# Prompt attention of a two-layer hybrid trunk: score tiles in two-bank pairs, masks moved from TensorE to GpSimd

## The edit

Score tiles of both groups (or of two key tiles of one group) stand side by side in two banks, and one exponential covers 128x1024. There are two such pairs of banks and eight SBUF buffers of 1024. Compressed and window scores, the diagonal tile of the chosen blocks and all chosen tiles of the first four query tiles contract over 64 rows, group 0 in rows 0 to 63 and group 1 in rows 64 to 127. The mask matmuls and their tables are gone; GpSimd zeroes the masked exponentials in place (`affine_select`, 128x1024, four units a query tile), and the values wait for it. Window and chosen sums share one pair of banks, the output product has one bank for both halves, and compressed sums, both transposes and the sample rows share one more. The order of all engines in the stage comes from one list, made by slot plans. GpSimd's sample work is cut into pieces behind the masks. Query loads are one of 128 rows, and two of 64 rows from the fifth query tile on.

```diff
-    e.dma_start(out=P.TRI4[:], in_=D['c_tri4']).then_inc(c.s, c.dma())
-    e.dma_start(out=P.TRIU4[:], in_=D['c_triu4']).then_inc(c.s, c.dma())
-    e.dma_start(out=P.CMREL4[:], in_=D['c_cmrel4']).then_inc(c.s, c.dma())
-    e.dma_start(out=P.SHIFT[:], in_=D['c_shift']).then_inc(c.s, c.dma())
...
+def pool_c_mask(e, P, l, u):
+
+    z = P.pool_c2
+    qt = u[0]
+    i = C_AT[u]
+    rows = min(127, 8 * qt + 7) if u[1] == 'c' else 128
+    pt = P.PT[i % NPT][0:rows, :].rearrange("p (h q) -> p h q", q=128)
+    e.wait_ge(P.act_c2.s, P.act_c2.at((l, 'exp') + u))
+    if u[1] == 'c':
+        e.affine_select(pt, pt, pattern=[[0, 8], [1, 128]], compare_op=ALU.is_ge, fill=0.0, base=128 * qt - 31,
+                        channel_multiplier=-16).then_inc(z.s, z.up((l, 'mask') + u))
+    elif u[1] == 'w' and u[2] == qt - 2:
+        e.affine_select(pt, pt, pattern=[[0, 8], [-1, 128]], compare_op=ALU.is_ge, fill=0.0, base=-1,
+                        channel_multiplier=1).then_inc(z.s, z.up((l, 'mask') + u))
+    else:
+        e.affine_select(pt, pt, pattern=[[0, 8], [1, 128]], compare_op=ALU.is_ge, fill=0.0, base=0,
+                        channel_multiplier=-1).then_inc(z.s, z.up((l, 'mask') + u))
+
+
+def pool_phase_c(e, P, l):
+    for u in C_RING:
+        if not c_masked(u):
+            continue
+        pool_c_mask(e, P, l, u)
+        if u[1] == 's':
+            pool_sample_step(e, P, l, u[0])
+
+
+def pool_sample_step(e, P, l, qt):
...
+    if qt == ROWS_AT - 1:
...
+    elif qt == ROWS_AT + 2:
+        pool_gather(e, P, l, 0, 1)
...
-C_ORDER = [u for qt in range(-1, NT + 1) for u in c_step(qt)]
-C_RING = [u for u in C_ORDER if u[1] != 'y']
-C_BANK = {u: i % 3 for i, u in enumerate(C_RING)}
...
-C_PT = {u: i % 6 for i, u in enumerate(C_EXPS)}
...
+NPT = 8
+def c_scores(qt):
+
+    out = [(qt + 1, 'c')] if qt + 1 < NT else []
+    if qt < 0:
+        return out
+    out += [(qt, 'w', kt) for kt in (qt, qt - 2, qt - 1) if kt >= 0]
+    out.append((qt, 's', ((0, qt), (1, qt))))
+    if qt < FIRST_CHOICE:
+        return out + [(qt, 's', ((0, kt), (1, kt))) for kt in range(qt)]
+    even = qt // 2 * 2
+    first, second = [[(qt, 's', ((g, kt), (g, kt + 1))) for kt in range(0, even, 2)] for g in range(2)]
+    return out + first + ([(qt, 's', ((0, even), (1, even)))] if even < qt else []) + second
...
+def c_masked(u):
+
+    if u[1] == 's':
+        return u[2][0][1] == u[0]
+    return u[1] == 'c' or u[2] != u[0] - 1
+
+
+def c_values_plan():
+
+    plan, ends, slot, count = [], {}, -1, 0
+    for qt in range(NT):
+        for us, free in ((C_WINDOW[qt], ends.get((qt - 1, 's'), -2) + 2), (C_CHOSEN[qt], None)):
+            if free is None:
+                free = ends[(qt, 'w')] + 2
+            for u in us:
+                at = max(C_AT[u] + (3 if c_masked(u) else 2), free, slot)
+                if at == slot and count == 2:
+                    at += 1
+                count = count + 1 if at == slot else 1
+                slot = at
+                plan.append((at, ('pv', u)))
+            ends[(qt, us[0][1])] = slot
+    return plan, ends
...
+Y_BANK = {(qt, nb): 6 for qt in range(NT) for nb in range(2)}
+Y_BANK[(NT - 1, 0)] = 0
+Y_BANK[(NT - 1, 1)] = 2
...
-    for h in range(2):
-        pr = slice(h * 64, h * 64 + 64)
-        for Q in (P.QZ, P.QA):
-            e.dma_start(out=Q[i][h][pr].rearrange("p a b -> p (a b)"), in_=P.D['qT_d'][pr, qt, :]).then_inc(g.s, g.dma())
-    g.mark((l, qt))
+        e.wait_ge(P.pe_c2.s, P.pe_c2.at((l, 'sc') + c_scores(qt - 3)[-1]))
+    src = P.D['qT_d'][:, qt, :]
+    e.dma_start(out=P.Q[i], in_=src).then_inc(g.s, g.dma((l, qt)))
+    if qt >= FIRST_CHOICE:
...
-        e.matmul(b[0:nv, :], P.KC2[:, 0:nv], P.QZ[qt % 3][g].rearrange("p a b -> p (a b)"), start=True, stop=False)
-        i = e.matmul(b[0:nv, :], P.SHIFT[:, qt, 0:nv], P.CMREL4[:], start=False, stop=True)
...
-        if mask is not None:
-            i = e.matmul(b[:], P.identb[:], mask[:], start=False, stop=True)
...
+    both = P.PP[i % 2]
+    if i >= 2:
+        e.wait_ge(P.act_c2.s, P.act_c2.at((l, 'exp') + C_RING[i - 2]))
     if kind == 'c':
         nv = min(127, 8 * qt + 7)
         if qt == 0:
             e.wait_ge(P.dve_c.s, P.dve_c.at((l, 'vc')))
+        e.wait_ge(P.q_load[qt % 3].s, P.q_load[qt % 3].at((l, qt)))
+        for g in range(2):
+            pr = slice(g * 64, g * 64 + 64)
+            mm = e.matmul(both[0:nv, g * 512:g * 512 + 512], P.KC2[pr, 0:nv], P.Q[qt % 3][pr], start=True, stop=True)
+    elif kind == 'w':
+        keys = slice(u[2] * 128, u[2] * 128 + 128)
+        for g in range(2):
+            pr = slice(g * 64, g * 64 + 64)
+            mm = e.matmul(both[:, g * 512:g * 512 + 512], P.KT2[pr, 1, keys], P.Q[qt % 3][pr], start=True, stop=True)
+    else:
+        free = qt < FIRST_CHOICE or u[2][0][1] == qt
+        if not free:
+            e.wait_ge(P.act_c2.s, P.act_c2.at((l, 'n', qt)))
+            e.wait_ge(P.dve_c2.s, P.dve_c2.at((l, 'n', qt)))
+        for h, (g, kt) in enumerate(u[2]):
+            keys = slice(kt * 128, kt * 128 + 128)
+            if free:
+                pr = slice(g * 64, g * 64 + 64)
+                mm = e.matmul(both[:, h * 512:h * 512 + 512], P.KA[pr, g, keys], P.Q[qt % 3][pr], start=True, stop=True)
+            else:
+                mm = e.matmul(both[:, h * 512:h * 512 + 512], P.KA[:, g, keys], P.QA[qt % 3][g], start=True, stop=True)
+    mm.then_inc(p.s, p.up((l, 'sc') + u))
...
+def pe_c_ready(e, P, l, u):
+
+    if c_masked(u):
+        e.wait_ge(P.pool_c2.s, P.pool_c2.at((l, 'mask') + u))
+    else:
+        e.wait_ge(P.act_c2.s, P.act_c2.at((l, 'exp') + u))
+
+
+def pe_c_values(e, P, l, u):
+
+    p = P.pe_c2
+    qt, kind = u[0], u[1]
+    pt = P.PT[C_AT[u] % NPT]
+    pe_c_ready(e, P, l, u)
+    tiles = u[2] if kind == 's' else ((0, u[2]), (1, u[2]))
+    units = C_CHOSEN[qt] if kind == 's' else C_WINDOW[qt]
+    if u == units[0] and kind == 's':
+        e.wait_ge(P.dve_c2.s, P.dve_c2.at((l, 'accw', qt)))
+    elif u == units[0] and qt > 0:
+        for g in range(2):
+            e.wait_ge(P.dve_c2.s, P.dve_c2.at((l, 'accs', qt - 1, g)))
+    for h, (g, kt) in enumerate(tiles):
+        last = u == (C_LAST[(qt, g)] if kind == 's' else units[-1])
         for h4 in range(4):
+            mm = e.matmul(P.PS[4 + g][:, h4 * 65:(h4 + 1) * 65], pt[:, h * 512 + h4 * 128:h * 512 + h4 * 128 + 128],
+                          P.VX[:, kt, 1 if kind == 'w' else 0, g, :], start=u == units[0] and h4 == 0,
+                          stop=last and h4 == 3 and (h == 1 or tiles[1][0] != g))
+    mm.then_inc(p.s, p.up((l, 'pv') + u))
...
-            e.activation(P.PT[C_PT[u]][0:rows, :], P.PS[C_BANK[u]][0:rows, :], AF.Exp, scale=0.125).then_inc(a.s, a.up((l, 'exp') + u))
+            if i >= NPT:
+                b = C_RING[i - NPT]
+                e.wait_ge(P.pe_c2.s, P.pe_c2.at((l, 'pv') + b + ((1,) if b[1] == 'c' else ())))
+            e.activation(P.PT[i % NPT][0:rows, :], P.PP[i % 2][0:rows, :], AF.Exp, scale=0.125).then_inc(a.s, a.up((l, 'exp') + u))
...
+        P.PP = [es.enter_context(nc.psum_tensor("pp%d" % i, [128, 1024], F32)) for i in range(4)]
+        P.PS = [P.PP[i // 2][:, (i % 2) * 512:(i % 2) * 512 + 512] for i in range(8)]
+        P.PAB = P.PP[2][:].rearrange("p (g x) -> p g x", g=2)
```

More of the change, by code:

```diff
@@ L97, in _consts @@
     c['cs_s'] = np.ascontiguousarray(np.broadcast_to(cs[T][None, :], (NSMP, 32)))
[L98 to L114, removed]
     addc = np.zeros((128, NT, 32), np.float32)
@@ L1509, in pool_sample_rows @@
[L1509 to L1517, removed]
@@ L1546, in pool_sample_rows @@
-    pool_gather(e, P, l, 0, ROW_ONCE)
-    e.wait_ge(P.pe_c2.s, P.pe_c2.at((l, 'sc', NT - 1, 'w', 1, NT - 1)))
-    pool_gather(e, P, l, 0, ROW_ONCE + 1)
+    NHS = P.NHS
+    Q3 = PJ2[0:N, 1280:1792].rearrange("p (h d) -> p h d", d=64)
+    if qt == ROWS_AT - 1:
+        s = P.cast_s
+        e.wait_ge(P.pj_load.s, P.pj_load.at(l))
+        for kc in range(2):
+            e.dma_start(out=P.wpw_s[:, kc, :], in_=D['w_pw'][l, kc * 128:(kc + 1) * 128, :]).then_inc(s.s, s.dma())
+        e.dma_start(out=P.wpl_s, in_=D['wpool_bd'][l]).then_inc(s.s, s.dma(l))
+        e.memset(P.QPAD[0:N], 0.0).then_inc(q.s, q.up())
+        e.wait_ge(P.row_load.s, P.row_load.at(l))
+        e.wait_ge(q.s, q.k)
+        e.tensor_tensor(P.CX[0:120], P.CX[0:120], P.CW[0:120].unsqueeze(1).to_broadcast([120, 4, 256]), ALU.mult).then_inc(q.s, q.up(('cx', l)))
+    elif qt == ROWS_AT:
+        e.wait_ge(q.s, q.k)
+        e.tensor_tensor(P.T1s[0:N], PJ2[0:N, 0:256], P.CWL[0:N], ALU.mult).then_inc(q.s, q.up())
+        for gi, pw in enumerate(POOL_W):
+            e.tensor_copy(P.XP[0:N, POOL_AT[gi] + pw - 1, :], PJ2[0:N, 768 + gi * 64:832 + gi * 64]).then_inc(q.s, q.up(('rows', l)))
+        e.wait_ge(q.s, q.k)
+        e.tensor_tensor(P.T1s[0:N], P.T1s[0:N], P.ROWS[0:N, 0, :], ALU.add).then_inc(q.s, q.up(('last', l)))
```

(152 more changed lines are left out.)

288 lines of the change are left out of this document (93 added, 195 removed).

## The program it belongs to

```python
# compressed: up to 127 blocks of 32 tokens, stride 16
s = einsum('ntgrd,ncgd->ngrtc', qg, kc) * scale
p_c = masked_probs(s, cmp_end[None, :] <= pos[:, None])
o_c = einsum('ngrtc,ncgd->ntgrd', p_c, vc)
imp = einsum('ngrtc,cs->ngts', p_c, overlap)        # then the 8 best of 32 blocks of 64 tokens
# chosen blocks: causal, scores of the blocks left out are masked
p_s = masked_probs(s2, kpos <= pos)
# window of 256 tokens
p = masked_probs(s, (kp <= qp) & (kp > qp - WINDOW) & (kp >= 0))
# all three, gated per head, times silu(z_c), then with two other mixers through W_out
xp = x + (concat(y_a, y_b, o) @ w_out)
```

## Baseline

| what | before |
|---|---|
| time, median of three runs | 1594.66 us (1592.66 to 1596.03) |
| profiled execution: its span, slowest core | 1594.5 us |
| spans of the eight cores | 1579.2 to 1594.5 us |
| busy: TensorE, ScalarE, VectorE, GpSimd | 1288.1, 890.2, 780.6, 315.9 us |
| exponentials (L1907): first and last start | 336.3 and 1403.6 us, 788 of them |
| stretch 360 to 400 us: busy TensorE, ScalarE, VectorE, GpSimd | 37.98, 27.59, 26.53, 0.00 us |
| stretch 1320 to 1360 us: the same | 38.85, 37.95, 18.78, 2.88 us |
| granted TensorE clock in these two stretches | 1.00, 1.00 |
| stretch 40 to 80 us: TensorE busy, share of the DMA engines | 22.47 us, 1.10 |

### Profiler output for the unedited kernel

One profiled execution on the slowest core, in us unless ns is written; L12 is line 12 of the kernel. 1 busy time (PEld: TensorE's weight loads), 2 busy tenths in 40 slices (PEclk: granted clock), 3 DMA queues, 4 the chain that ended last, 5 costly groups with the idle time before them and its releaser, 6 DMA issues.

```text
span 1594.5 us, 36947 instructions; the slowest of 8 cores (1579.2 to 1594.5 us)
## 1 busy us (share of the span) xinstructions
PE 1288.1 (81%) x11736; PEld 722.0 (45%) x11736; DVE 780.6 (49%) x2067; ACT 890.2 (56%) x1660; POOL 315.9 (20%) x460
## 2 busy tenths in 40 slices
PE   1587899979889998767347889998897999977765
PEld 0233454534444554555333444545343555545553
DVE  2255666646565442343035556765565554333432
ACT  2244654536678996344134546643475899944342
POOL 7422243310110000112013233333002000011110
PEclk9989999979999999897558989999798999988976
DMA  8933654464665553978933345455365556438843
GB/s 147 177 88 95 139 126 108 115 123 123 124 157 123 139 108 80 154 140 163 168 82 84 84 93 154 112 124 130 101 144 120 136 134 138 107 75 148 157 69 66
DMA packets 140290, 193.61 MB, mean 121 GB/s; under 512 B 49856, under 2 KB 115322, under 8 KB 133290
## 3 DMA queue, kind: packets, MB, share of 16 engines
q0 software_dynamic: 29888, 75.59, 29.4%
q1 hardware_dynamic: 110218, 115.67, 27.6%
HBM read 225.23 MB, written 51.31 MB: 173 GB/s over the span
## 4 chain that ended last, share of the span: by engine, by line
PE 59%; DMA 9%; DVE 9%; issue 8%; ACT 6%; POOL 4%; SPq 3%; DVEq 0%; ACTq 0%; POOLq 0%
PE ps L799 10%; PE ps L1829 7%; PE ps L1860 6%; PE ps L1815 6%; PE ps L881 6%; DMA arena<-cache_win 4%; PE ps L2182 4%; PE ps L2203 4%; DMA qT_d<-arena 2%; PE ps L1817 2%; PE ps L1810 2%; PE ps L804 1%; DMA arena<-g_k 1%; PE ps L1847 1%; ACT arena L1907 1%
## 5 line engine op out<-in xcount | busy, mean ns | idle before, releaser
L1907 ACT ACTIVATE arena<-ps 128x512 bf16<-128x512 f32 (+8 forms) x788 | 433.5, 597 | 117.2 <-PE ps L1860 46.0
L1860 PEld LDWEIGHTS ps<-VX,arena 128*128 128x128 bf16 x2896 | 163.9, 98 | 180.7 <-issue 127.8
L799 PE MATMUL ps<-arena 128*128 128x512 bf16 x896 | 210.5, 394 | 9.9 <-DVE arena L1198 5.0
L1860 PE MATMUL ps<-VX,arena 128*128 128x65 bf16 x2896 | 207.2, 194 | 7.8 <-ACT arena L1907 3.9
L1815 PE MATMUL ps<-arena,KA 128*128 128x512 bf16 x544 | 204.0, 380 | 0.1
L881 PE MATMUL ps<-arena 128*128 128x512 bf16 (+2 forms) x768 | 159.8, 367 | 18.5 <-DVE arena L1139 9.1
L1829 PE MATMUL ps<-arena 128*128 128x512 bf16 x512 | 162.9, 392 | 4.5 <-DVE arena L2026 2.4
L799 PEld LDWEIGHTS ps<-arena 128*128 128x128 bf16 x896 | 88.7, 101 | 125.9 <-issue 35.8
L881 PEld LDWEIGHTS ps<-arena 128*128 128x128 bf16 x768 | 76.5, 101 | 95.9 <-issue 30.5
L2279 ACT COPY arena<-ps 128x1024 bf16<-128x1024 bf16 x64 | 63.6, 1011 | 59.0 <-PE ps L2182 58.5
L2182 PE MATMUL ps<-identb,arena 128*128 128x128 bf16 x896 | 71.7, 248 | 29.9 <-ACT arena L2279 17.2
(11 more groups left out here) (370 smaller groups left out, 2091.8 us busy)
## 6 DMA issues: line engine op xcount, KB each, us to landing
stage<-xp SPq DMA_DIRECT2D x16, 512.0 KB, 7.4
arena<-qT_d SPq DMA_DIRECT2D x128, 64.0 KB
arena<-xp SPq DMA_DIRECT2D x16, 512.0 KB, 4.9
x<-arena SPq DMA_DIRECT2D x16, 512.0 KB
stage<-x SPq DMA_DIRECT2D x16, 512.0 KB, 4.8
arena<-x SPq DMA_DIRECT2D x16, 512.0 KB, 5.1
y_p<-arena SPq DMA_DIRECT2D x16, 512.0 KB
win_s<-cache_win SPq DMA_DIRECT2D x32, 255.0 KB, 4.2
```

Source lines behind the costliest of these rows:

```text
L799: i = e.matmul(ps[:, 0:BW], P.WINB[:, kc, c0:c0 + 128], HT[:, kc, :], start=kc == 0, stop=kc == 7)
L1860: i = e.matmul(bank[:, h4 * 65:(h4 + 1) * 65], pt[:, h4 * 128:(h4 + 1) * 128], P.VX[:, kt, 1 if kind == 'w' else 0, g, :], start=first and ...
L1907: e.activation(P.PT[C_PT[u]][0:rows, :], P.PS[C_BANK[u]][0:rows, :], AF.Exp, scale=0.125).then_inc(a.s, a.up((l, 'exp') + u))
```

## Forecast, written ahead of the run

The prediction took TensorE to bound the attention stage in both layers. It summed 90 us off TensorE, less 32 for masks and 12 for early tiles, plus 2 for tables, to 48 us saved: 1547 us, range 1508 to 1596.

## Measured

The edit cost 1.5% of the run time.

The kernel became slower: 1629.88 us in the median of four runs (1615.92 to 1641.95) against 1593.66 us before; the ratio is 1.0148 with a 95% interval of 1.0092 to 1.0205, about 24 us more. The two runs of the kernel after that are left took 1615.92 us, the one that the traces describe, and 1625.60 us.

What follows compares the result with a forecast made beforehand.

Steps and rivals of the forecast that it cites:

- TensorE bounds the stage; its floor falls by 45 us a layer: Attention stage, both layers: TensorE, busy 38.0 to 38.9 of 40 us, is the limit; 45 of about 285 us go.
- 27 were counted: Attention stage, each layer: 124 mask matmuls taken off TensorE at 0.22 us each, 27 us saved.
- Row halves work at the same time, 18 us a layer more: TensorE, attention stage: 83 pairs of half-row matmuls a layer run at once, saving 0.22 us each, 18 us.
- One exponential of double width takes 0.95 us: ScalarE, attention stage: estimated 0.95 us against 1.06 for two single exponentials, so ScalarE stays behind TensorE.
- A mask takes 1.5 us, which costs 1 us a tile, 32 us in all, since the values queue behind it: GpSimd masks, each query tile: 0.9 to 2.4 us, likeliest 1.5; values queue on in-order TensorE, 32 us lost.
- 12 us for the early tiles and the shared banks: Short early tiles: VectorE's chains, the one shared bank and masks delayed by GpSimd's sample work lose 12 us.
- 2 us for the tables: Table loads, in a stretch with the DMA engines full: no longer loading them saves 2 us.
- A slower kernel needs masks of 2.5 us, and comes to 1630: Rival, GpSimd masks: four make 10 us; 4 us stall in 32 tiles, 128 against 90; chance of slower 0.11.

## Afterwards

### Why the prediction was wrong

The forecast was 1547 us; the chip took 24 us more than before, not 48 less. The main cause of the loss is that GpSimd's masks stop VectorE: with the selects left out the kernel took 1582 us, and with the same selects run on buffers that nobody reads, and the values waiting for none of them, it took 1618 us, as with the real ones (1616 and 1626). The main reason why no gain stood against it is that the work taken off TensorE was not what set the pace.

- "TensorE bounds the stage; its floor falls by 45 us a layer." This is the step that failed. It read the busy share (38.9 of 40 us) as a limit, and the 0.48 us from one chosen unit to the next as TensorE's work. Value matmuls start 0.03 us apart, so a unit of one score and four value matmuls needs about 0.22 + 4 x 0.03 = 0.34 us, an estimate from these rows. The rest was waiting. Counted from start to start, TensorE's matmuls of seven late tiles make 112 of 138 us and ScalarE's instructions 111, and two thirds of the exponentials there (154 of 223) started 0.14 us after their score was complete. So the pace was a round trip in which the two engines waited for each other, and neither one's own limit. The kernel before without its mask matmuls gained 11.6 us a layer where 27 were counted. TensorE's busy time did fall by 90 us, just the figure that was forecast, and the time rose. In the Trainium skill, "Perfetto Trace Analysis", section "Identifying the Most-Contended Engine", matmul busy time is called no good measure of how close TensorE is to its limit, because matmuls are pipelined. The trace agrees: the share is the union of instructions listed at 0.19 us that start every 0.03.
- "Row halves work at the same time, 18 us a layer more." They do (two of 64 rows in 0.43 us, two of 128 rows in 0.59). What that brought in time was not tried alone; where TensorE and ScalarE wait for each other, it can bring only what lies in the round trip.
- "One exponential of double width takes 0.95 us." It is busy 1.02 us and comes every 1.07 us in the late tiles, against 1.06 for two single ones. As ScalarE's own cost 0.95 was near: at the fastest, double ones start 0.90 us apart and two single ones 2 x 0.48 = 0.96. But in the late tiles the next pair of scores is complete only as the exponential before it ends (at 582.39 us and 582.44 us in one case), so nothing of it came through there. With each double exponential split into two single ones again, and the pairs of banks kept, the stage took 3.5 us a layer more.
- "A mask takes 1.5 us, which costs 1 us a tile, 32 us in all, since the values queue behind it." The select takes 1.08 to 1.28 us (1.09 in the median, a few up to 1.44), and the loss is 16.6 us a layer, 33 in all. The path was wrong, so that 32 is close to 33 is luck. The values lost no time to the latency of a mask. VectorE's operations with two SBUF operands stood still during selects, 25 us more VectorE time a layer, and TensorE waited for VectorE at the shared banks. The Trainium skill has this in "SBUF — State Buffer", section "SBUF: two separate sides": the port pair that VectorE and GpSimd share is an exclusive lock for the whole instruction, and a VectorE operation with two SBUF inputs needs it against a GpSimd operation that reads SBUF, as the select does. The trace agrees on which ones are hit: 728 ns in place of 425 with two SBUF operands, 425 as before with one in PSUM. In these runs a waiting VectorE operation also did not get its turn between selects that followed one another without a gap: 3.73 us for one of 0.16.
- "12 us for the early tiles and the shared banks." This term was too small. Measured without masks on either side, the restructured kernel is 7.7 us a layer slower than the old one (a stage of 278.1 us with no selects against 270.4 with no mask matmuls): 5.4 up to the first tile's output, 5.1 from there to the eighth tile, 1.9 behind the 15th, and 4.9 faster between. The early loss alone is 21 us in both layers. With the second half of the output product written into its one bank without waiting until VectorE had read the first half, the selects running as before, the kernel took 1610 us, and the stage 5.7 us a layer less (8.7 less up to the eighth tile, some of it given back later). So this bank is a large part; its share without selects was not run. What the shared bank of the compressed sums costs alone, and what the clock (62 us a layer at half speed, 19 before, 52 without selects) adds to the waits that come ahead of it, was not isolated.
- "2 us for the tables." The first exponential starts 2.4 us earlier (331.8 to 329.4 us in the median of the cores), which fits, with nothing run to single it out.
- "A slower kernel needs masks of 2.5 us, and comes to 1630." It came out slower with masks of 1.1 us, so the condition of that rival was wrong as well, and that the median of all four runs is 1629.88 us is luck. Its 10 us for four masks are also no more than an early tile has: the first tiles took 12 to 14 us before. And its sum leaves out the 12 us for the early tiles.

Put together, a layer: -11.6 (masks off TensorE, in the old order) + 7.7 (pairs, row halves, banks) + 16.6 (selects against VectorE) = +12.7 us. These are differences along one chain of kernels, so they must add up to what the stage lost; that twice it, 25 us, less 2 for the earlier start, comes near the 24 measured shows that the loss lies in this stage.

### What to carry to other kernels

Before counting matmuls taken away as time, read an engine's pace from the starts of neighbours and look at what its queue stands at between them, for TensorE above all: two engines that wait for each other in turn can both look busy. Before moving work to GpSimd, look at which of VectorE's operations have both operands in SBUF and stand on a short chain between TensorE's instructions: the price of the GpSimd work is paid there, not in its own latency. When a wider exponential costs the ring one of its stages and the output a bank, weigh the turns that TensorE then makes with VectorE in the shortest tiles, where they also cost the clock.

### What the runs showed of the hardware

- A select of 7 or 23 partitions x 1024 takes as long as one of 128 (1.08 to 1.09 us), so masking a short compressed tile holds GpSimd no less.
- Two exponentials of 128x512 behind one another take 0.49 + 0.59 = 1.08 us to the end of the second, and one of 128x1024 takes 1.02. From start to start the fastest were 0.48 and 0.90 us.
- Ahead of the paired scores of the late tiles the instruction list has three semaphore waits in a row (score buffer, and twice the chosen blocks' masks). At 581.45 us the exponential that the first one waits for is signalled, the three pass 0.11 us apart, and the weight load starts at 581.77, 0.32 us behind the signal. Taking the two repeated ones away was not tried.
- Where TensorE idled more, the granted clock was lower: 0.85 and 28.4 us busy in the window from 360 to 400 us, against 1.00 and 38.0 us before. Two matmuls of 64 rows took 0.61 us at 335 us, in a stretch at half clock, and 0.43 us at 585 us, at the full clock.
